# S5 input handed over through a DRAM scratch, S5 output sums in wider matmuls, and half of an FFN group moved into the end of the mixer

**Profile.** How to read it: one execution, slowest core, us unless ns; L and a number is a source line. 1 busy time by engine, 2 the same in 40 slices (tenths; PEclk the granted TensorE clock), 3 DMA queues, 4 the chain that set the end, 5 groups by cost and what they waited for, 6 DMA issues and landing times.

```text
span 1165.8 us, 19595 instructions; the slowest of 8 cores (1150.0 to 1165.8 us)
## 1 busy us (share of the span) xinstructions
PE 903.2 (77%) x7080; PEld 509.1 (44%) x7136; DVE 540.7 (46%) x875; ACT 466.5 (40%) x821; POOL 60.4 (5%) x103
## 2 busy tenths in 40 slices
PE   0156565557688988988456499999999999999996
PEld 0044343344456656655132144444444444444454
DVE  6756845446588888888512122133213321322132
ACT  3426325336277576565243243125312531331122
POOL 2101201001011010100000000000000000000000
PEclk9996677769789999998667789999999999999999
DMA  5591495947652542316462710131013101300130
GB/s 186 157 200 42 87 123 106 117 95 102 133 119 77 152 101 78 97 46 205 155 210 105 258 50 1 37 127 55 1 37 127 55 1 37 127 1 1 37 109 19
DMA packets 56624, 109.84 MB, mean 94 GB/s; under 512 B 27473, under 2 KB 32226, under 8 KB 54514
## 3 DMA queue, kind: packets, MB, share of 16 engines
q1 hardware_dynamic: 53330, 88.66, 24.1%
q0 software_dynamic: 3200, 19.93, 12.4%
HBM read 105.83 MB, written 37.63 MB: 123 GB/s over the span
## 4 chain that ended last, share of the span: by engine, by line
PE 58%; DMA 12%; DVE 11%; SPq 6%; ACT 6%; issue 5%; DVEq 0%; ACTq 0%
PE bankA L859 13%; PE bankV L859 13%; PE pairW L872 7%; PE pairO L872 6%; SPq L422 5%; DMA U<-uT 4%; DMA glas<-S 4%; PE bankA L581 3%; PE pairW L789 2%; PE pairW L782 2%; PE pairO L820 2%; DMA x1r<-x_scratch 2%; PE bankA L594 1%; PE pairW L785 1%; PE pairW L800 1%
## 5 line engine op out<-in xcount | busy, mean ns | idle before, releaser
L859 PE MATMUL bankA<-h2T,wg 128*128 128x512 bf16 (+1 forms) x866 | 180.6, 349 | 23.8 <-ACT sgt L1179 23.1
L859 PE MATMUL bankV<-h2T,wu 128*128 128x512 bf16 (+1 forms) x863 | 180.5, 350 | 1.7 <-DVE actT L1590 0.8
L1590 DVE TENSOR_TENSOR actT<-sgt,bankV 128x512 bf16<-128x512 f32 (+1 forms) x110 | 66.4, 607 | 204.4 <-PE bankV L859 190.9
L1179 ACT ACTIVATE sgt<-bankA 128x512 f32<-128x512 f32 (+1 forms) x110 | 57.5, 533 | 170.6 <-PE bankA L859 166.4
L859 PEld LDWEIGHTS bankA<-h2T,wg 128*128 128x128 bf16 x880 | 79.3, 98 | 105.0 <-issue 26.3
L859 PEld LDWEIGHTS bankV<-h2T,wu 128*128 128x128 bf16 x880 | 80.4, 99 | 86.5 <-issue 5.3
L581 PE MATMUL bankA<-hT,win 128*128 128x256 bf16 (+3 forms) x648 | 86.3, 297 | 12.6 <-ACT vb L963 11.4
L872 PE MATMUL pairW<-wd,actT 128*128 128x512 bf16 x389 | 86.4, 379 | 5.4 <-DVE actT L1590 5.1
L581 PEld LDWEIGHTS bankA<-hT,win 128*128 128x128 bf16 (+1 forms) x648 | 67.0, 109 | 26.7 <-issue 14.8
L872 PE MATMUL pairO<-wd,actT 128*128 128x512 bf16 x345 | 76.9, 379 | 0.4
L872 PEld LDWEIGHTS pairW<-wd,actT 128*128 128x128 bf16 x396 | 38.4, 98 | 52.4 <-issue 6.9
(11 more groups left out here) (281 smaller groups left out, 1363.1 us busy)
## 6 DMA issues: line engine op xcount, KB each, us to landing
x_scratch<-xf SPq DMA_DIRECT2D x17, 512.0 KB, 3.2
x1r<-x_scratch SPq DMA_DIRECT2D x17, 512.0 KB, 4.7
x1o<-x_scratch SPq DMA_DIRECT2D x17, 512.0 KB, 4.2
wst<-w_in SPq DMA_DIRECT2D x8, 1032.0 KB, 9.5
xt<-xp SPq DMA_DIRECT2D x16, 512.0 KB, 7.1
xf<-xp SPq DMA_DIRECT2D x16, 512.0 KB, 5.4
yp<-ot SPq DMA_DIRECT2D x16, 512.0 KB, 2.9
wg_bf<-w_gate POOLq DMA_DIRECT2D x8, 704.0 KB, 24.5
```

Of the source, the lines that this page charges most:

```text
L859: ins = mm(bk[:, 0:ng], lhsT=wt[:, kt, ff * 128:(ff + 1) * 128], rhs=h2T[:, kt, 0:ng], start=kt == 0, stop=kt == 7)
L1179: actv(sgt[ff % 2][:, 0:ng], bank("a", "gate", gi, ff)[:, 0:ng], AF.Silu).then_inc(*T.up("act_ffn", ("free", "gate", gi, ff), ("sgt", gi, ...
L1590: tt(actT[:, ff, 0:ng], sgt[ff % 2][:, 0:ng], bank("v", "up", gi, ff)[:, 0:ng], ALU.mult).then_inc(*T.up("dve_ffn", ("free", "up", gi, ff) ...
```

**Old kernel.**

| | us |
|---|---|
| time, median of 3 runs | 1161.59 (1156.64 to 1286.01) |
| profiled execution, its own time | 1167.41 |
| its span on the slowest core (core 4) | 1165.8 |
| busy PE / DVE / ACT / POOL | 903.2 / 540.7 / 466.5 / 60.4 |
| bytes moved by DMA | 109.84 MB in 56624 packets, 27473 of them under 512 B |

**Task.**

```python
h = rms_norm(x, g_pre_mix)
q, k, v, g, gk_lr, u = jnp.split(h @ w_in, cuts, axis=-1)
...                                    # GLA in chunks of 64 tokens -> o_gla
bu = jnp.einsum('blgj,gnj->blgn', ug, bb)             # S5: u into 32 groups of states
h_s = associative_scan(abar, bu) + abar_powers * h0   # complex diagonal state
y = Re(einsum('gjn,blgn->blgj', c, h_s)) + d_skip * u
y5 = gelu(y); y5 = rms_norm(y5 * sigmoid(y5 @ w_s5_glu), s5_norm)
x = x + rms_norm(concat([o_gla, y5]) @ w_o, g_post_mix)
h = rms_norm(x, g_pre_ffn)             # D = 1024, DFF = 2816
x = x + rms_norm((silu(h @ w_gate) * (h @ w_up)) @ w_down, g_post_ffn)
```

**Patch.** The sixteen copies per half (32 per block) are replaced by four writes into a DRAM scratch and one read, issued after both halves of u are there; uT and U4 are laid out anew. S5's direct terms are summed over several places of the chunk in one matmul, in blocks 1 to 8. Gate and up weights lie in two halves, converted in pieces of 704 columns, each issued after a matmul group of the mixer; the down weights are no longer converted in DRAM but loaded by GpSimd's queue straight into SBUF once the mixer is through. The first FFN group is normalized in the last block's stretch, and the first 11 of its 22 gate and up steps stand between the last BACK's steps. In the setup, ScalarE casts all of w_in, GpSimd builds the CA tables, and the loads of the initial states are issued among block 0's FRONT.

The core of the diff:

```diff
+    u4d = nc.dram_tensor("u4_scratch", [T5, 32, 4, 4 * NCH], BF16, kind="Internal").ap()
-    wd_b = nc.dram_tensor("wd_bf16", [DFF, D], BF16, kind="Internal").ap()
...
         for i in range(nb):
-            merge([MIDG(blocks[i])])
-            convert(6)
-        convert(100)
+            merge([MIDG(blocks[i]), CASTS(i)])
+        g.wait_ge(*T.at("mixer_pe"))
+        g.wait_ge(*T.at("mixer_dve"))
+        for k in range(NFF):
+            if k == NFF // 2:
+                g.wait_ge(*T.at("x1_out", 16))
+                g.wait_ge(*T.at("x1_out", 15))
+            g.dma_start(out=wds[k // 11][:, k % 11, :], in_=w_down[k * 128:(k + 1) * 128, :]).then_inc(
+                *T.up("dma_wd", ("wd",), by=16))
...
         def FRONT(b):
             u = uTs[b.par]
-            for fh in range(2):
-                yield (21, 27.5)[fh]
-                s.wait_ge(*T.at("u", b.idx, fh))
-                if b.idx >= 1:
-                    s.wait_ge(*T.at("full", "C", b.idx - 1, 2 * fh + 1))
-                for j in range(4):
-                    for s_ in range(T5):
-                        s.dma_start(out=U4[32 * s_:32 * s_ + 32, 8 * fh + j:8 * fh + 8:4, 0:b.ncx],
-                                    in_=u[32 * j:32 * j + 32, 2 * fh:2 * fh + 2, s_, 0:b.ncx]).then_inc(
-                            *T.up("dma_u4_%d" % fh, ("U4", b.idx, 2 * fh + 1), by=16))
+            yield 27.5
+            s.wait_ge(*T.at("u", b.idx, 0))
+            s.wait_ge(*T.at("u", b.idx, 1))
+            if b.idx >= 1:
+                s.wait_ge(*T.at("full", "C", b.idx - 1, 3))
+            for j in range(4):
+                s.dma_start(out=u4d[:, :, j, :].rearrange("s q e -> q s e"),
+                            in_=u[32 * j:32 * j + 32, :, :, :].rearrange("p s f c -> p s (f c)")).then_inc(
+                    *T.up("dma_u4d", ("u4d", b.idx), by=16))
+            s.wait_ge(*T.at("u4d", b.idx))
+            s.dma_start(out=U4.rearrange("p j f c -> p (j f c)"),
+                        in_=u4d.rearrange("s q j e -> (s q) (j e)")).then_inc(*T.up("dma_u4", ("U4", b.idx), by=16))
...
-                for s_ in range(T5):
-                    oc = slice(ft * BT + s_, ft * BT + T5 * n, T5)
-                    for part in range(2):
-                        mm(W[:, oc], lhsT=DG[:, ft, part, :], rhs=ucol(s_),
-                           start=(ft % 2 == 0 and s_ == 0 and part == 0), stop=False, skip_group_check=True)
-                    for tau in range(s_ + 1):
-                        mm(W[:, oc], lhsT=KT[:, ft, tau, :], rhs=ucol(s_ - tau), start=False, stop=False,
-                           skip_group_check=True)
...
+                    for part in range(2):
+                        mm(Wt, lhsT=DG[:, ft, part, :], rhs=u[:, :, ft, :], start=(ft % 2 == 0 and part == 0), stop=False,
+                           skip_group_check=True)
+                    for tau in range(T5):
+                        mm(Wt[:, tau:T5, :], lhsT=KT[:, ft, tau, :], rhs=u[:, 0:T5 - tau, ft, :], start=False, stop=False,
+                           skip_group_check=True)
...
         def TAIL(i):
...
+            for n in (2, 3):
+                yield (0.5, 0.6)[n - 2]
+                tr(n)
+            for ff in range(TFF):
+                yield 16 + 3.5 * ff
+                if ff == 0:
+                    p.wait_ge(*T.at("h2T", 3))
+                gate_up(0, ff)
...
-            for ff in range(NFF):
-                for nm, wt, ring in (("gate", wg, "a"), ("up", wu, "v")):
...
+            for ff in range(TFF if gi == 0 else 0, NFF):
+                gate_up(gi, ff)
```

More of the change, by code:

```diff
@@ L17 @@
 NFF = 22
+FH = DFF // 2
 SEQ = 2048
@@ L257, in build_once, with nextgroup, spots @@
     gfirst = [0, 4, 8, 12, 16]
-    WCOL = [0, 256, 768, 1792, DFF]
+    TFF = NFF // 2
+    def nextgroup(gi):
+        return list(range(gfirst[gi + 1], min(gfirst[gi + 1] + 4, 17))) if gi + 1 < len(groups) else []
+    def spots(gi):
+        return (14, 16, 18, 20) if gi == 0 else (6, 10, 14, 18)
     def Xv(b):
@@ L275, in pipeline @@
         merge(norm(0))
-        merge([FRONT(blocks[0])] + norm(1))
+        merge([FRONT(blocks[0])] + norm(1) + ([START()] if START else []))
         for i in range(nb + 1):
@@ L339, in pool_prog, with pwb, xb, nq @@
         asel(col1, [[8, NSEQ]], 7, -1, ("col1",))
+        T.after(g, "pool_tables")
+        g.wait_ge(*T.at("params"))
+        g.wait_ge(*T.at("PW"))
+        def pwb(pw):
+            return pw.unsqueeze(3).to_broadcast([128, T5 + 1, 16, 16])
+        def xb(x):
+            return x.unsqueeze(1).to_broadcast([128, T5 + 1, 16, 16])
+        def nq(ins, *events):
+            ins.then_inc(*T.up("pool_tables", *events))
+        nq(g.tensor_tensor(CAre, xb(Cre), pwb(PWre), ALU.mult))
+        nq(g.tensor_tensor(tPA, xb(Cim), pwb(PWim), ALU.mult))
+        nq(g.tensor_tensor(CAimN, xb(Cre), pwb(PWim), ALU.mult))
+        seq(g.tensor_tensor(tPB, xb(Cim), pwb(PWre), ALU.mult))
+        nq(g.tensor_tensor(CAre, CAre, tPA, ALU.subtract))
+        seq(g.tensor_tensor(CAimN, CAimN, tPB, ALU.add))
+        seq(g.tensor_scalar(CAimN, CAimN, -1.0, None, ALU.mult), ("CA",))
         g.wait_ge(*T.at("wcast", 7))
-        g.wait_ge(*T.at("wcast", 6))
         for k in range(4):
@@ L347, in pool_prog, with convert, CASTS @@
         cvt = []
[L348 to L359, removed]
+        for half in range(2):
+            for dst, src, nm in ((wg_b, w_gate, "wg"), (wu_b, w_up, "wu")):
+                for kt in range(8):
+                    for c0 in (half * FH, half * FH + FH // 2):
+                        cvt.append((dst[kt * 128:(kt + 1) * 128, c0:c0 + FH // 2],
+                                    src[kt * 128:(kt + 1) * 128, c0:c0 + FH // 2], nm, half))
+        def convert():
+            if cvt:
+                dst, src, nm, half = cvt.pop(0)
+                g.dma_start(out=dst, in_=src).then_inc(*T.up("dma_%s%d_cast" % (nm, half), ("cast", nm, half), by=16))
+        def CASTS(i):
+            for ft in range(4):
+                yield (4, 7, 11, 15)[ft]
+                g.wait_ge(*T.at("full", "C", i, ft))
+                convert()
+            if i < LAST:
+                for fh in range(2):
+                    yield (19, 25)[fh]
+                    g.wait_ge(*T.at("full", "u", i + 1, fh))
+                    convert()
+                for ti in range(2):
+                    yield (39, 41)[ti]
+                    g.wait_ge(*T.at("full", "kv", i + 1, ti))
+                    convert()
         def MIDG(b):
@@ L467, in xload, with wload_ffn @@
                 *T.up("dma_x1r%d" % (n % 2), ("x1r", n), by=16))
[L469 to L475, removed]
+        def wload_ffn(nm, half, dst, src):
+            s.wait_ge(*T.at("cast", nm, half))
+            for kt in range(8):
+                s.dma_start(out=dst[:, kt, :], in_=src[kt * 128:(kt + 1) * 128, half * FH:(half + 1) * FH]).then_inc(
+                    *T.up("dma_%s%d" % (nm, half), (nm, half), by=16))
         def TAIL(i):
@@ L480, in TAIL @@
                 s.wait_ge(*T.at("full", "g", LAST, 1))
-                wcols("wg", wg, wg_b)
+                wload_ffn("wg", 0, wgs[0], wg_b)
+                wload_ffn("wu", 0, wus[0], wu_b)
+                yield 24
+                s.wait_ge(*T.at("carry", LAST))
+                s.wait_ge(*T.at("full", "C", LAST, 3))
+                s.wait_ge(*T.at("attT", LAST))
+                s.dma_start(out=gpre_row, in_=g_pre_ffn.partition_broadcast(128)).then_inc(
+                    *T.up("dma_gpre", ("gpre_row",), by=16))
+                xload(0)
+                xload(1)
+                yield 37
+                xload(2)
+                xload(3)
                 return
@@ L484, in TAIL @@
             s.wait_ge(*T.at("Hpb", LAST))
[L485 to L489, removed]
-            s.wait_ge(*T.at("mixg", LAST))
-            wcols("wu", wu, wu_b)
-        pipeline(FRONT, MIDG, MIDS, BACK, NORM, TAIL)
+            s.wait_ge(*T.at("mixg", LAST))
+            wload_ffn("wg", 1, wgs[1], wg_b)
+            yield 16
+            s.wait_ge(*T.at("full", "E", LAST))
+            wload_ffn("wu", 1, wus[1], wu_b)
+            yield 24
+            xload(4)
+            xload(5)
+        pipeline(FRONT, MIDG, MIDS, BACK, NORM, TAIL, STATES)
         s.wait_ge(*T.at("Sg", LAST, 3))
@@ new lines, in BACK @@
+                if b.first:
+                    uf = u[:, :, ft, 0:SCOL].rearrange("p s (q l) -> p s q l", l=3)[:, :, :, 1:3]
+                    hf = Hpb[:, :, :, 0:SCOL].rearrange("p r i (q l) -> p r i q l", l=3)[:, :, :, :, 0:2]
+                    for s_ in range(T5):
+                        for part in range(2):
+                            mm(Wt[:, s_, :], lhsT=DG[:, ft, part, :], rhs=uf[:, s_, :, :],
+                               start=(ft % 2 == 0 and s_ == 0 and part == 0), stop=False, skip_group_check=True)
+                        for tau in range(s_ + 1):
```

(125 more changed lines are left out.)

136 lines of the change are left out of this document (59 added, 77 removed).

**Estimate beforehand.** The handoff was taken to bound the early blocks, TensorE with VectorE close behind the late ones, while TensorE idles at the mixer's end. 30 + 25 + 50 = 105 us off 1161.6 gave 1055 us, range 1010 to 1110.

**After the run.** The edit saved 10.2% of the run time.

| | before | after |
|---|---|---|
| time, median, us | 1162.45 (4 runs) | 1041.26 (1039.93 to 1047.02, 4 runs) |
| ratio, 95% interval | | 0.8984 [0.8938, 0.9029] |
| profiled execution / span of its slowest core, us | 1167.41 / 1165.8 | 1047.02 / 1045.5 |
| packets, of them under 512 B | 56624, 27473 | 43196, 5057 |

10.2% faster, 121 us; 1055 us was forecast, with 1010 to 1110 around it. The ratio compares fast runs alone: one run of the kernel before, 1286.01 us, fell into a slower state of the chip and is left out of it.

The account below looks back on a forecast made before the run.

Parts of the forecast that it names:

- early blocks: Handoff of the S5 input ends last; five larger copies per block for thirty-two take about 30 us off.
- mixer's end: Half of the first FFN group's gate and up work, and its normalization, fill idle TensorE time: 50 us net.
- other traffic: In the early blocks, what stays after the handoff change, so about 30 us gained, less than the rows' 45 us.
- Late blocks: Wider matmuls in S5's output sums save TensorE time; VectorE limits the gain to 4 to 5 us per block, 25 us.
- The way to slower: Both landings of the new handoff take 34.89 us, exposed in each of eight blocks: 280 us lost, 1335 us; slower 0.04.

**Why the time came out inside the range, and which terms were wrong.**

The sum was 30 us from the early blocks, 25 from the late ones, 50 from the mixer's end. The traces say 72, 3 and 46 us between the medians of the eight cores (68, 8 and 47 on core 0; a stage ends at a block's mark, the start of its gating matmuls, here of blocks 2 and 7, the last at the FFN's first down matmul). The total held, 105 forecast for 121, because the first term was too small and the second too large, which is luck. A wrong cause stands behind the first and a wrong price behind the second.

**Early blocks: the step that failed was to give the waits to the small copies.** The chain before showed a copy landing in 34.89 us and a queue held for 10.59 us, and the forecast booked that to 32 copies per block. The main cause of the measured outcome is the conversion of the weights, which filled the DMA engines in bursts behind each early block and which the change cuts into smaller pieces, spaced and fewer per block. With the conversions alone changed so, the kernel before took 1119.3 us, 43 us less, and in the median of the eight cores block 2's mark came 58.0 us earlier, of the 71.6 us that the whole change gives (64.5 of 67.9 us on core 0). With the handoff alone changed, the kernel before took 1140.1 us, 22 us less, and that mark came 27.6 us earlier: the two overlap, since either one removes part of the same meeting of copies and bursts. In the changed kernel, with its spaced conversions, the 32 copies put back cost 3.5 us (1044.8 us), within what the intervals leave open; bursts put back alone cost 12 us (1053.3 us), and both together 30 us (1071.1 us). So the change's most visible part is worth nearly nothing beside a part that the forecast named only as "other traffic". Whether the size of the conversions, their spacing or their number per block matters most was not separated.

The sign was in the trace before. In block 0 a plain store of the GLA states, large pieces and no shuffle, landed just as late, ahead of the copies that the chain showed (chain of waits, core 4: start us, length us):

```profile
137.43 45.19 DMA glas<-S
```

The first burst was issued at the same moment (timeline of GpSimd, core 4: start us, us):

```profile
136.87 3.02 POOL L359 DMA_DIRECT2D wg_bf<-w_gate  x6
```

From 137 to 184 us the DMA engines were busy throughout. A small copy and a large store that are late together point to what they share.

The Trainium skill ("DMA: Bandwidth & Descriptors", section "Queues, rings and completion order") says that each DMA engine takes turns, packet by packet, between the queues that have work for it. The traces agree as far as they go: copies on one queue landed in at most 7.6 us with spaced conversions on the other and in up to 38.4 us with bursts; the order of packets inside an engine is in no trace here. The queue that carries the conversions moved its 19.93 MB in 3200 packets before and in 14112 after, so the packets that the copies met became smaller too. The Trainium skill's "Rules for kernel authors", on the same page, would have many small transfers joined into a large one, below 64 KB being mostly overhead. Here copies of 8 KB, put back, cost 3.5 us of 1041: joined transfers paid only where bursts were in the way, 22 us in the kernel before.

**Late blocks: a wrong price.** The forecast took 139 and 148 ns for each narrow matmul of the direct terms, a group's busy time over its count, thought that most of their 92.7 us would go with the width, some 70, and that VectorE would let only 4 to 5 us per block through. These busy times overlap: counted once, the direct terms took 64.5 us before and 42.1 us after. Nor was it the width. Three more narrow matmuls of 64 columns cost 0.17 us (0.89 ns per column), two wide ones of 256 columns 0.40 us (0.78 ns per column), and the columns are as many as before. The edit also moved the states' part of the sums, matmuls onto 32 output partitions, which had stood in groups of eight between the full-width ones, into one group of 32 per tile of 128 features. The trace puts 0.12 us on each change from one kind to the other, eight per tile before and two after: 0.72 us per tile, some 23 us over eight blocks, of the 31 us by which the three groups fell on core 0 (93.4 to 62.4 us). In block 0, where the matmuls stayed narrow and only the states' part was moved, they fell from 8.6 to 5.5 us. The forecast does not name this. No run widened the matmuls and left the states' part between them; with both put back the kernel took 1059.8 us, 18.6 us more, against the 25 us forecast. That VectorE limits these blocks is not shown: it was busy for 191 us of their 218 on core 0 after.

That blocks 3 to 7 gained only 3 to 8 us against the kernel before has a cause that the forecast left out: the conversions, now spread over these blocks. In the kernel before, with the conversions alone spaced, these five blocks took 226.3 to 237.3 us on the eight cores, where they had taken 226.2 to 227.1 us; in the changed kernel they took 216.5 to 231.1 us, 217.2 to 223.2 us with bursts put back and 216.3 to 217.0 us with bursts and copies.

**The mixer's end: the right size, half the mechanism.** The forecast was 50 us net for moving half a group's gate and up work, and its normalization, into idle TensorE time. Measured, 47 us on core 0; but with those 11 steps put behind the mixer again the kernel took 1057.3 us, so the move is worth 16 us, not the 38 us that its matmuls take (22 groups of 1.73 us). 7.5 us more hang on loading and normalizing the second group's rows early (1064.8 us without). The rest, some 20 us on core 0, was not taken apart; before, TensorE waited 22.0 us there for the first group's normalized rows, and after 5.2 us. The clock has a share in it that no run measured. Before, the FFN began at the lower of TensorE's two levels (granted 0.50, which is 1.2 of 2.4 GHz), behind 30 us in which TensorE was busy for 12.15 us; its first eight gate matmuls took 3.57 us, and the eight at 677.95 us, at a granted clock of 1.00, took 1.73 us (chain of waits, core 4: start us, length us):

```profile
671.42 3.57 PE bankA L859 x8
...
677.95 1.73 PE bankA L859 x8
```

In the stretch from block 8's gating matmuls to the first down matmul the granted clock was 0.84 on core 0 before and 0.95 after.

**The way to slower did not come.** Two landings in series were feared at 34.89 us each; the read's longest on core 0 was 3.0 us. That, too, is owed to the conversions: with the handoff alone changed and the bursts left in, it was 28.0 us.

Still open: put back, copies with bursts, narrow matmuls with the states' part between them, and the FFN's steps behind the mixer with the rows loaded late cost 30, 18.6 and 23.6 us, 72 of the 121 us together (they were not run as one). The rest lies in the size of the conversions, the order of the setup, the early normalization and the direct load of the down weights, of which only the first was run, together with the spacing and the number per block.

**What to carry to other kernels.**

When a small transfer lands ten times later than its median, look at what else the DMA engines carry then, and whether a large, regular transfer is late too; if so, make the background traffic smaller and space it first. A change of the late transfer's shape may look right and be worth 3.5 us. Do not price a matmul by a group's busy time over its count when short groups alternate: they overlap, so read the starts of neighbouring rows. When a change has several parts, take a duration for each from a stage of its own, and test the inconspicuous ones: here the conversions carried the early blocks, the place of the states' part the late ones, and early rows a third of what moving the FFN's steps and the rows gave together.

**What the runs showed of the hardware.**

At the full granted clock, from start to start, wide matmuls whose output columns stand four apart in PSUM took 0.40 us for two of 256 columns, where 32 of the input projection, also of 256 columns, took 3.59 us, 112 ns each. That the stride is the reason is not shown. A change between full-width matmuls and those onto 32 output partitions cost some 0.12 us; with eight changes per feature tile instead of two, the 1152 matmuls of the states' part showed 45.7 us of busy time instead of 23.8, much of it overlapped by their neighbours.
